# A hybrid decoder step on eight cores: the first rows taken in the order of landing, one tile's squares on VectorE, and the f weights asked for earlier, in two halves

### What does this kernel compute?

```python
h = _rmsnorm(x, g_mix)
z = h @ w_in                       # 1024 -> 4608 columns, cut into u, q, f, v, og, ga, gb
u, q, f, v, og, ga, gb = jnp.split(z, offs, axis=-1)
# branch A: trailing means of u over 2, 4, 8 and 16 tokens, a map per group, w_a
# branch B: f = lb + (1-lb) sigmoid(f), k = 1-f, S_t = diag(f_t) S_{t-1} + k_t outer v_t,
#           o_t = S_t^T silu(q_t), rmsnorm per head, silu(og), w_b
m = jax.nn.sigmoid(ga) * ya + jax.nn.sigmoid(gb) * yb
x = x + m @ w_out
x = x + jnp.square(jax.nn.relu(_rmsnorm(x, g_mlp) @ w_up)) @ w_down
```

### Which lines change?

On every engine the first group's order becomes 0, 1, -1, 2, 3 (ScalarE: squares of 0, -1, 2, 3, then the scaling of -1 and 3). The squares of tile 1 are summed on VectorE instead of ScalarE. GpSimd asks for f as soon as tile 0 has landed, ahead of any root, as two loads of 256 columns each; the first two f products wait for the first half, the last two for the second. The later up weights, which land in the same blocks, count on the blocks' own semaphores.

```diff
-            for t in range(-1, 4):
+            for t in (0, 1, -1, 2, 3):
                 xt(0, t)
...
+                if g == 0 and m == 2:
+                    h.wait_ge(S["f2_in"], 16)
+                feature(("f", g, m), wf[m // 2], m % 2, g, S["f_mm"], S["sf_"], ci(g, m))
...
+            x_sq(0, 0)
             x_sq(0, -1)
-            x_sq(0, 0)
-            x_n(0, -1)
-            x_sq(0, 1)
             x_sq(0, 2)
             x_sq(0, 3)
+            x_n(0, -1)
             x_n(0, 3)
...
-            hT_ev(0, -1)
             x_n(0)
+
+            h.wait_ge(Sx[1], 16)
+            h.scalar_tensor_tensor(out=xn[1], in0=xr[1], scalar=1.0 / 1024.0, in1=xr[1], op0=ALU.mult, op1=ALU.mult, accum_out=st[:, 8:9]).then_inc(S["x_sqd"], 1)
+            hT_ev(0, 0)
             x_n(1)
-            hT_ev(0, 0)
             x_n(2)
             hT_ev(0, 1)
+            hT_ev(0, -1)
             hT_ev(0, 2)
             hT_ev(0, 3)
...
+            def load_f(i):
+                h.dma_start(out=view(o_w + 4096 * i, 2048, BF16), in_=w_in[SLOT["f"], :, 2048 * i:2048 * i + 2048], max_dma_last_dim=DESC).then_inc(S["f2_in"] if i else Sw["f"], 16)
...
             h.wait_ge(Sx[0], 16)
-            x_rs(0, -1)
-            h.wait_ge(Sx[1], 16)
-            load_block("f")
+            load_f(0)
+            load_f(1)
             x_rs(0, 0)
             load_block("v")
-            for t in range(1, 4):
+            for t in (1, -1, 2, 3):
                 x_rs(0, t)
```

More of the change, by code:

```diff
@@ L24 @@
 SLOT = {n: i for i, n in enumerate(("f", "v", "u", "q", "og", "ga0", "ga1", "gb0", "gb1"))}
+HOME = tuple(SLOT)
 SEMAPHORES = (
@@ L35 @@
     "const", "xn0", "hT", "hTs", "scan", "dlt", "kt", "qt", "v_", "sgate", "pstep", "pooled", "hist", "us_", "plS", "Ev", "AT", "Tst",
-    "Smb", "red", "ob", "ya", "t2", "oadd", "h2g", "fold1", "fold", "foldb", "skv", "fin", "yas", "ybs",
+    "Smb", "red", "ob", "ya", "t2", "oadd", "x_sqd", "h2g", "fold1", "fold", "foldb", "skv", "fin", "yas", "ybs",
     "aT", "dsum", "d_x", "d_y",
     "x_rs", "rstd", "Sm", "mrg", "sfm", "peps", "padd", "gstep", "d_r1", "d_r2",
-    "pk_in", "sp_in", "wp_in", "wa_in", "wb_in", "wo_in", "gf_in", "row_out", "nps_out", "nhp_out", "kA_in",
+    "pk_in", "sp_in", "wp_in", "wa_in", "wb_in", "wo_in", "gf_in", "f2_in", "row_out", "nps_out", "nhp_out", "kA_in",
 )
@@ L129, in build_program @@
         Sss = [es.enter_context(nc.semaphore(f"s0_out{i}")) for i in range(4)]
-        Swup = [es.enter_context(nc.semaphore(f"wup_in{i}")) for i in range(8)]
         Swdn = [es.enter_context(nc.semaphore(f"wdn_in{i}")) for i in range(6)]
@@ L149, in build_program @@
         wblk = [view(o_w + 8192 * i, 4096, BF16).rearrange("p (k n) -> p k n", k=8) for i in range(9)]
+        wf = [view(o_w + 4096 * i, 2048, BF16).rearrange("p (k n) -> p k n", k=8) for i in range(2)]
         wa = view(take(8192), 4096, BF16).rearrange("p (c n) -> p c n", c=4)
@@ L275, in xi, with sqi @@
         def xi(g, t):
-            return 4 * g + t + 2
+            return 4 * g + t + 2 if g else {0: 1, 1: 2, -1: 3, 2: 4, 3: 5}[t]
+        def sqi(g, t):
+            return 4 * g + t + 1 if g else {0: 1, -1: 2, 2: 3, 3: 4}[t]
         def ti(g, t):
@@ L394, in f_unit @@
                         h.wait_ge(S["hTs"], g)
-                feature(("f", g, m), wblk[SLOT["f"]], m, g, S["f_mm"], S["sf_"], ci(g, m))
+                if g == 0 and m == 2:
+                    h.wait_ge(S["f2_in"], 16)
+                feature(("f", g, m), wf[m // 2], m % 2, g, S["f_mm"], S["sf_"], ci(g, m))
             def u_unit(g, m):
@@ L802, in up_unit @@
                 if g == 0 and f % 4 == 0:
-                    h.wait_ge(Swup[f // 4], 16)
+                    h.wait_ge(Sw[HOME[f // 4]], 32)
                 if f == 0:
@@ L864, in x_sq @@
                     h.wait_ge(Sx[t], xuse("N", g))
-                if xi(g, t) > 1:
-                    h.wait_ge(S["x_sq"], xi(g, t) - 1)
+                if sqi(g, t) > 1:
+                    h.wait_ge(S["x_sq"], sqi(g, t) - 1)
                 h.activation(out=sqj[0:rows, :], in_=src[0:rows, :], func=AF.Square, scale=1.0 / 32.0, accum_out=st[0:rows, z:z + 1]).then_inc(S["x_sq"], 1)
@@ L1197, in relu_samples @@
                 h.activation(out=rt[0][:, 0:512], in_=ps[:, 3, :], func=AF.Relu).then_inc(S["rt"], 1)
-            squares = [(S["x_sq"], 17)]
+            squares = [(S["x_sq"], 16)]
             def square_of(rows, x, out, z, done):
@@ L1249, in x_n @@
                 h.wait_ge(S["x_rs"], xi(0, t))
+                if t == 1:
+                    h.wait_ge(S["x_sqd"], 1)
                 if t == 2:
@@ L1742, in load_wup @@
             def load_wup(j):
-                h.dma_start(out=wblk[j].rearrange("p k n -> p (k n)"), in_=w_up[j], max_dma_last_dim=DESC).then_inc(Swup[j], 16)
+                h.dma_start(out=wblk[j].rearrange("p k n -> p (k n)"), in_=w_up[j], max_dma_last_dim=DESC).then_inc(Sw[HOME[j]], 16)
             def load_wdn(i):
@@ L1768, in x_rs @@
                 z = 48 if t < 0 else 8 * t
-                h.wait_ge(S["x_sq"], xi(g, t))
-                if g == 0 and t < 0:
+                if g == 0 and t == 1:
+                    h.wait_ge(S["x_sqd"], 1)
+                else:
+                    h.wait_ge(S["x_sq"], sqi(g, t))
+                if g == 0 and t == 0:
                     h.wait_ge(S["const"], 1)
@@ L1960, in load_n @@
                 if g == 1:
-                    h.wait_ge(S["x_sq"], xi(0, t))
+                    if t == 1:
+                        h.wait_ge(S["x_sqd"], 1)
+                    else:
+                        h.wait_ge(S["x_sq"], sqi(0, t))
                     if t < 3:
@@ L2200, in rows_first, with in_block @@
         return np.ascontiguousarray(w.reshape(-1, 128, n).transpose(1, 0, 2).reshape(128, -1))
+    def in_block(n):
+        w = wi[:, C0[n]:C0[n] + 512]
+        if n == "f":
+            return np.concatenate([rows_first(w[:, 0:256], 256), rows_first(w[:, 256:512], 256)], 1)
+        return rows_first(w, 512)
     wi = f(w_in)[0]
@@ L2205 @@
         "meta": f(meta_tokens),
-        "w_in": np.stack([rows_first(wi[:, C0[n]:C0[n] + 512], 512) for n in SLOT]), "w_poolT": f(np.transpose(f(w_pool)[0], (2, 0, 1)).reshape(128, 512)),
+        "w_in": np.stack([in_block(n) for n in SLOT]), "w_poolT": f(np.transpose(f(w_pool)[0], (2, 0, 1)).reshape(128, 512)),
         "w_a": rows_first(f(w_a)[0], 1024), "w_b": rows_first(f(w_b)[0], 1024), "w_out": rows_first(f(w_out)[0], 1024),
```

### What does the profiler show before the change?

One profiled execution on the slowest core, in us unless ns is written; L12 is line 12 of the kernel. 1 busy time (PEld: TensorE's weight loads), 2 busy tenths in 40 slices (PEclk: granted clock), 3 DMA queues, 4 the chain that ended last, 5 costly groups with the idle time before them and its releaser, 6 DMA issues.

```text
span 908.4 us, 14697 instructions; the slowest of 8 cores (903.1 to 908.4 us)
## 1 busy us (share of the span) xinstructions
PE 870.2 (96%) x4912; PEld 422.7 (47%) x4912; DVE 424.9 (47%) x706; ACT 324.2 (36%) x561; POOL 215.8 (24%) x288
## 2 busy tenths in 40 slices
PE   1898999999999999999999999999999999999996
PEld 1565654454444444454444444444444444455443
DVE  4476646675767767573563213442133422233232
ACT  4454526364455536442143312333023321233311
POOL 4082330644335451734300100001000010000200
PEclk9999999999999999999999999999999999999999
DMA  7999973546282643996799812104133001300011
GB/s 151 176 161 211 153 147 120 146 119 173 66 232 63 143 139 140 181 196 119 141 218 213 139 70 73 44 1 64 55 90 75 1 24 47 116 1 2 10 40 47
DMA packets 84677, 97.75 MB, mean 108 GB/s; under 512 B 39661, under 2 KB 56685, under 8 KB 84588
## 3 DMA queue, kind: packets, MB, share of 16 engines
q1 hardware_dynamic: 69132, 66.10, 26.8%
q0 software_dynamic: 15264, 30.41, 22.3%
q10 hardware_dynamic: 208, 0.30, 0.2%
HBM read 92.34 MB, written 26.11 MB: 130 GB/s over the span
## 4 chain that ended last, share of the span: by engine, by line
PE 89%; DMA 3%; DVE 3%; issue 2%; ACT 1%; POOL 1%; DVEq 0%; ACTq 0%; SPq 0%; POOLq 0%
PE ps L845 24%; PE ps L812 18%; PE ps L385 14%; PE ps L810 7%; PE ps L503 6%; PE ps L425 5%; PE ps L382 3%; PE ps L447 3%; PE ps L383 2%; PE ps L462 2%; DMA arena<-w_in 1%; DMA arena<-meta 1%; DMA arena<-sth 1%; DVE arena L1266 1%; PE ps L535 0%
## 5 line engine op out<-in xcount | busy, mean ns | idle before, releaser
L845 PE MATMUL ps<-arena 128*128 128x512 bf16 x1024 | 221.8, 379 | 0.0
L812 PE MATMUL ps<-arena 128*128 128x512 bf16 x768 | 166.3, 379 | 0.0
L845 PEld LDWEIGHTS ps<-arena 128*128 128x128 bf16 x1024 | 100.1, 98 | 120.9 <-issue 0.4
L385 PE MATMUL ps<-arena 128*128 128x512 bf16 x672 | 154.3, 379 | 1.0 <-DVE arena L1399 0.7
L1652 DVE TENSOR_TENSOR arena<-arena 128x512 bf16<-128x512 f32 x128 | 88.3, 692 | 124.7 <-ACT arena L1192 124.7
L1192 ACT ACTIVATE arena<-ps 128x512 f32<-128x512 f32 x128 | 76.4, 597 | 149.4 <-PE ps L812 105.3
L1761 POOL TENSOR_SCALAR arena<-arena 128x1 f32<-128x1 f32 (+3 forms) x67 | 15.5, 231 | 454.0 <-ACT arena L1204 407.1
L812 PEld LDWEIGHTS ps<-arena 128*128 128x128 bf16 x768 | 75.1, 98 | 90.8 <-issue 0.4
L1204 ACT ACTIVATE arena<-arena 128x1024 bf16<-128x1024 f32 (+2 forms) x35 | 36.1, 1033 | 192.0 <-DVE arena L1669 171.5
L385 PEld LDWEIGHTS ps<-arena 128*128 128x128 bf16 x672 | 64.5, 98 | 77.9 <-issue 2.8
L1669 DVE SCALAR_TENSOR_TENSOR arena<-ps,arena 128x1024 f32<-128x1024 f32 x15 | 19.3, 1283 | 112.9 <-PE ps L845 112.9
(11 more groups left out here) (154 smaller groups left out, 929.3 us busy)
## 6 DMA issues: line engine op xcount, KB each, us to landing
arena<-xp SPq DMA_DIRECT2D x32, 512.0 KB, 5.7
arena<-w_in POOLq DMA_DIRECT2D x9, 1024.0 KB, 27.7
x1d<-arena SPq DMA_DIRECT2D x16, 512.0 KB, 4.2
arena<-w_up POOLq DMA_DIRECT2D x8, 1024.0 KB, 16.2
arena<-x1d SPq DMA_DIRECT2D x16, 512.0 KB, 4.2
y_p<-arena SPq DMA_DIRECT2D x15, 512.0 KB, 2.9
h2d<-arena SPq DMA_DIRECT2D x16, 256.0 KB, 2.7
arena<-sth SPq DMA_DIRECT2D x16, 256.0 KB, 4.3
```

The source lines that it names most:

```text
L385: i = h.matmul(ps[:, b, :], lhsT=w, rhs=H[:, k, 0:512], start=(k == 0), stop=(k == 7))
L812: i = h.matmul(ps[:, b, :], lhsT=w, rhs=h2[:, k, :], start=(k == 0), stop=(k == 7))
L845: i = h.matmul(ps[0:rows, b + half, :], lhsT=aT[:, f, 128 * t:128 * t + rows], rhs=wdn[f][:, half * 512:(half + 1) * 512], start=(f == 0), ...
```

### What were the times without the change?

| what | value |
|---|---|
| median of 3 runs | 910.53 us (908.78 to 910.55) |
| profiled execution: own time, span of its slowest core | 909.94 us, 908.4 us |
| spans of the eight cores | 903.1 to 908.4 us |
| TensorE matmul busy | 870.2 us, 96% of the span |
| VectorE, ScalarE, GpSimd busy | 424.9, 324.2, 215.8 us |
| chain that ended last: TensorE, DMA, VectorE, issue | 89%, 3%, 3%, 2% |

### Did it help?

About level: a run takes 0.32% less time than it did.

The changed kernel took 907.87 us (median of 12 runs; 906.08 at the lowest), beside 910.86 us for the kernel before in the same comparison (median of 12; 908.78 at the lowest): a ratio of 0.9968, 95% interval 0.9954 to 0.9981, which is 2.9 us or 0.3%.

The account below looks back on a forecast made before the run. TensorE was taken to bound the kernel, with its long wait at the start. The first f product 3 to 4.5 us earlier, later work mostly shifting along, was taken as 3.3 us: 907.2 us, between 904.9 and 909.6.

Parts of the forecast that it names:

- the weights behind f follow in time: Behind the start: later weight blocks follow about 3 us earlier too, since the transfers no longer pause after x.
- the dependent work shifts along: After the first f product: what comes behind is dependent work that mostly shifts along with the earlier start.
- the sum: At the start: last x tile's landing, 13.5 to 15 us, plus about 6.5 us gives h^T at 20 to 21.5.

Follow-up runs that it names:

- rows alone: Against the changed kernel, f is one block asked for behind the first root and tile 1's landing; row order and VectorE's squares stay: 907.81 us, 0.9980.
- second comparison: Changed kernel, unaltered, and one with f as one block and tile 1's squares on ScalarE, beside the kernel before: 905.07 and 905.67 beside 909.22 us.

### Why was the prediction right, and which step of it failed?

The forecast was 907.2 us, 3.3 us less; measured were 907.87 us, 2.9 us less by the ratio. Size and direction were right, and so was the frame: TensorE waits at the start, two conditions (f landed, and h^T whole) release it, and moving f alone is not enough.

**The main cause.** Before the change, the first f product hung on the landing of the short tile (16 sample and 16 meta rows, asked for last by ScalarE), on both its paths: ScalarE squared that tile first, at 9.3 to 10.9 us, and GpSimd asked for f only behind its root. With the change both hang on x tile 0, whose squares began at 5.6 to 8.2 us; the first product followed them by 14.2 us on every core. It came 2.7 us earlier in the mean of the eight cores (24.02 to 21.34 us), and from there to the end a core needed 880.4 to 883.9 us before and 880.0 to 882.0 after. With only the order of the rows and f's early request kept, f as one block and tile 1's squares back on ScalarE, the kernel was as fast as with everything (905.67 beside 905.07 us, both 0.9957 of the kernel before): these two carry the gain, and the halves and VectorE's squares add none. Of the two the order does more: with f asked for behind the first root as before, it moved the mean start by 2.7 us (to 21.31), since that root is now tile 0's and f too is asked for earlier, at 8.8 to 11.0 us. Asking for f at tile 0's landing moved it by another 1.1 us when f was one block (20.23 us); as two halves it cost GpSimd 0.7 us more, and little of that was left (21.34 us, 20.96 in a second execution).

**What was right.** That f alone could not give the start: with f asked for early and the rows as before, it moved by 1.1 us in the mean and no core waited for f any more, so h^T held it; with the rows alone it moved by 2.7, and four of eight cores waited for f. The times of the runs do not show this as the starts do: f alone gained 2.4 us and the rows alone 1.8, and their intervals (0.9963 to 0.9985 and 0.9970 to 0.9990) overlap with that of the change. That the weights behind f follow in time: no wait of TensorE for a transfer appeared between the first f product and 120 us on any core of the changed kernel. That the dependent work shifts along: the rest took 881.7 us in the mean of the cores before, 881.0 (cores 2 to 5) and 881.1 in the two executions after.

**The step that failed.** I had the last x tile hold h^T: f's packets were to delay its landing to 13.5 to 15 us, and then ScalarE would square it at once and 6.5 us would remain. The packets delayed it by little, if at all (the longest x transfer took 0.1 to 0.8 us more than before on the cores 2 to 5, and as long as before in the mean of a second execution), and its squares started at 12.5 to 13.7 us there, 13.23 on core 5. But 6.9 to 8.8 us, not 6.5, remained to the end of h^T, 8.8 on core 5, since the new holder is not the last tile but GpSimd's queue: behind tile 0's landing it asks for f twice, 1.68 us, then takes tile 0's root, the request for v and the other roots in turn, with VectorE's squares of tile 1 on that way, so that tile 3's root began 2.56 us after its squares were done. The time from tile 0's squares to the first product was 14.2 us on every core, whenever the last tile landed, and it fell to 13.5 or 13.6 on every core when f was asked for once. The landing came out shorter and the rest longer, and the two misses offset each other: h^T was whole at 19.4 to 22.0 us on the cores 2 to 5, 20 to 21.5 forecast. That h^T came out right is luck, and with it part of the size. The first product also starts 0.35 us behind the end of h^T (22.00 and 22.35 us on core 5), which the sum left out; the start moved by 2.7 us, 3 to 4.5 forecast.

**A miss in the bound on f alone.** I wrote that an earlier f could give no more than 1.6 us, from one core. With f early alone the kernel gained 2.4 us (ratio 0.9974, 0.9963 to 0.9985). For the start the bound held (1.1 us). For the time, the spans of the compared runs tell more: time is that of the slowest core, and which core that is depends on a second thing, a dip of TensorE's granted clock between 60 and 75 us, which the prediction did not know. In the profiled executions all ten cores at a mean clock of 0.996 had this dip, and one other, at 0.997; so the last column counts it.

| kernel | runs | mean of 8 cores | slowest core | core-runs at a mean clock of 0.996 or less |
|---|---|---|---|---|
| before | 16 | 905.26 us | 907.96 us | 27 of 128 |
| changed kernel, first comparison (spans of the kernel before not kept) | 9 | 903.09 us | 906.08 us | 6 of 72 |
| f early alone | 7 | 904.07 us | 905.43 us | 0 of 56 |
| rows alone | 9 | 903.13 us | 906.20 us | 18 of 72 |
| before, second comparison | 7 | 905.36 us | 907.67 us | 23 of 56 |
| order and early f only | 4 | 901.55 us | 903.70 us | 10 of 32 |
| changed kernel, second comparison | 4 | 901.87 us | 903.40 us | 2 of 32 |

(A core-run is one core in one run; the last column counts them by the mean clock over the run, and the two columns before it are means over the runs.) In the mean of the cores f alone gave 1.2 us, near the 1.1 of the start, and the rows 2.1. In the slowest core f alone gave 2.5: none of its 56 core-runs had the dip, and among the cores at 0.998 or more the slowest fell by 0.7 us only (906.1 to 905.4). The rows alone gave 1.8, with a quarter of their core-runs in the dip, about as many as before. In the rows of the table that have both, the cores at 0.996 or less took 2.0 to 2.9 us longer than those at 0.998 or more. In the second comparison the changed kernel gained 3.5 us in the mean of the cores and 4.3 in the slowest. Of that 2.6 us is left among the cores at 0.998 or more (904.3 to 901.7 in the mean), near the 3.1 us by which the profiled starts differ; the rest went with the rarer dip (23 of 56 to 2 of 32 core-runs). The 2.9 of the first comparison lies within the intervals of both.

**Open.** What makes the dip, and whether the change makes it rarer, was not tried: it was seen in 2 of 32 core-runs of the changed kernel in one comparison and 6 of 72 in the other, and in 10 of 32 without the halves and VectorE's squares. Nor was it tried why TensorE waits 1.6 us for VectorE at that place on some cores and 2.1 on others. The times with f as one block, and with tile 1's squares on ScalarE, each taken back alone, are single runs; what is shown of them is the start, on eight cores each.

### What carries over to other kernels?

Where a start has two conditions, look for what both hang on: here a 32-row tile that came 3 us behind the first x tile stood first in every engine's order, and taking the rows as they land moved both. Cost the queue of every engine behind the new first event, requests for transfers among them, before a transfer is blamed: two requests instead of one cost 0.7 us of the start and bought nothing. And where the time is that of the slowest of eight cores, read all eight: the mean of the cores followed the start, and the slowest core added to it a dip of the clock, whose share differed between kernels (0 of 56 to 23 of 56 core-runs) for reasons that were not found.

### What did the runs show of the hardware?

TensorE's granted clock fell around one short wait. In the eight profiled executions (64 cores) TensorE's wait for VectorE that ends at 63 to 71 us took 2.1 us on 27 cores and 1.6 to 1.7 on 37; with f early alone, and in the second execution of the changed kernel, it was the shorter one on all eight. On 11 of the 27 the granted clock of one or two 5 us stretches around the wait fell, to 0.66 at the lowest, and was back at 1.00 by 75 us; a share below 1.00 means that part of the stretch ran at 1.2 instead of 2.4 GHz. On none of the 37 did it fall there. What costs is the dip, not the half microsecond of wait: from the first f product to the end the 11 cores took 882.7 us in the mean, the other cores with the longer wait 880.9, and those with the shorter one 881.2 (on the 60 cores whose spans are read).

The landing of the first x tile differs by core and execution: the same 512 KB, first in SyncE's queue, had tile 0's squares start anywhere from 5.2 to 8.2 us in the six executions that take it first, and since 14.2 us follow in the changed kernel, this alone spreads its starts over 2.6 us. The spread has a pattern: in each of these executions four cores begin at 5.2 to 6.9 us and four at 7.1 to 8.2, and the late four are one of each of the pairs 0 and 1, 2 and 3, 4 and 5, 6 and 7; which of the two is late changes from execution to execution. The first pair of the changed kernel's second execution, core 0 and then core 1:

```profile
5.48 1.06 ACT L878 ACTIVATE arena<-arena 128x1024 bf16<-128x1024 f32 x1 [1.46 <-DMA arena<-xp]
```

```profile
7.42 1.06 ACT L878 ACTIVATE arena<-arena 128x1024 bf16<-128x1024 f32 x1 [3.40 <-DMA arena<-xp]
```

Why one of two is late was not tried. In a time that counts the slowest of eight cores, four late ones were there each time.
